# Recurrent layer: sixth and seventh modulation block ahead of the inverse, the later ones moved forward

## The diff under test

Block 5 (the sixth) is run between the transposes and the key scores of group B, block 6 between the first output product of group A's recurrence and the first round of the inverse. The blocks 7 to 11 take the places that are left: 7 and 8 end the rounds one and two, 9, 10 and 11 stand between the two products of the rounds three to five. Before, round one ended with 5, round two with 6, round three held 7 and ended with 8, rounds four and five held 9 and 10, and 11 came behind the last round.

```diff
@@ pe_bscores
             for t in range(2):
                 pe_turn(f"vb{t}", [cv(8 + h)[:, t * P:(t + 1) * P] for h in range(4)])
+            pe_ada(5)
             for n, o in (("kkb", 4), ("qkb", 0)):
@@ pe_mix
             pe_decay()
             pe_bscores()
             pe_chunk_out(0)
+            pe_ada(6)
             for k in range(1, 6):
                 pe_lx("gdn", k, 0, MASKED2, XI2)
                 if k < 4:
                     pe_chunk_in(k)
-                else:
-                    pe_ada(k + 5)
-                if k == 3:
-                    pe_ada(7)
+                if k > 2:
+                    pe_ada(k + 6)
                 pe_xlx("gdn", k, 0, LX2, XT2)
                 if k < 4:
                     pe_chunk_out(k)
-                    pe_ada((5, 6, 8)[k - 1])
-            pe_ada(11)
+                if k < 3:
+                    pe_ada(k + 6)
             pe.wait_ge(vector_done, at("gdn ready"))
```

## What the kernel has to compute

```python
def chunk_gated_delta_rule(q, k, v, beta, g):
    ...
    decay = jnp.exp(jnp.where(causal, gc[..., :, None] - gc[..., None, :], -jnp.inf))
    kb = k * beta[..., None]
    amat = jnp.where(strict, jnp.einsum('bhncd,bhnsd->bhncs', kb, k) * decay, 0.0)
    rhs = jnp.concatenate([v * beta[..., None], kb * jnp.exp(gc)[..., None]], -1)
    sol = lax.linalg.triangular_solve(amat, rhs, left_side=True, lower=True, unit_diagonal=True)
    ...
def second_block(x, c, ctx, c_ctx, w_ada, b_ada, ...):
    for layer in range(DEPTH):
        mod_l = (jax.nn.silu(c) @ w_ada[layer] + b_ada[layer])[:, None, :]
        mod_c = jax.nn.silu(c_ctx) @ w_ada[layer] + b_ada[layer]
        ...
```

## Where the time went without the edit

| | |
|---|---|
| median of 3 executions | 1970.29 us (1969.9 to 1972.29) |
| profiled execution, its own time | 1969.74 us |
| span of the profile | 1967.9 us, mean granted TensorE clock 0.996 |
| TensorE matmul busy | 1928.8 us (98%) |
| VectorE busy | 1229.5 us (62%) |
| ScalarE busy | 391.8 us (20%) |
| chain that ended last | PE 89%, DVE 9%, ACT 1%, issue 1% |

### Its profile

How to read it: one execution, slowest core, us unless ns; L and a number is a source line. 1 busy time by engine, 2 the same in 40 slices (tenths; PEclk the granted TensorE clock), 3 DMA queues, 4 the chain that set the end, 5 groups by cost and what they waited for, 6 DMA issues and landing times.

```text
span 1967.9 us, 26200 instructions
## 1 busy us (share of the span) xinstructions
PE 1928.8 (98%) x11386; PEld 1373.9 (70%) x11386; DVE 1229.5 (62%) x1736; ACT 391.8 (20%) x813; POOL 34.2 (2%) x65
## 2 busy tenths in 40 slices
PE   8999999999999999999999999999999999999998
PEld 7786669944675896448854558888884466669973
DVE  4555748775547687735425876455555767836776
ACT  3323020000315100032113733111110112321110
POOL 0000000000000000000000000000000000000000
PEclk8999999999999999999999999999999999999999
DMA  6435855654443555532151011222223452224442
GB/s 253 181 144 211 342 209 193 219 230 160 180 184 122 210 208 223 206 129 103 74 213 44 1 43 68 94 92 91 86 86 149 173 221 108 86 87 171 172 168 89
DMA packets 27363, 296.24 MB, mean 151 GB/s; under 512 B 3232, under 2 KB 3648, under 8 KB 10352
## 3 DMA queue, kind: packets, MB, share of 16 engines
q1 hardware_dynamic: 19728, 261.83, 35.2%
q0 software_dynamic: 7520, 32.74, 4.7%
HBM read 293.48 MB, written 1.08 MB: 150 GB/s over the span
## 4 chain that ended last, share of the span: by engine, by line
PE 89%; DVE 9%; ACT 1%; issue 1%; DMA 0%; SPq 0%; DVEq 0%; ACTq 0%
PE bank L347 87%; DVE small L884 1%; PE bank L710 1%; DVE arena L905 1%; PE bank L808 0%; DMA X<-in_x 0%; DVE arena L721 0%; DVE arena L506 0%; DVE arena L664 0%; DVE arena L879 0%; DVE arena L898 0%; ACT arena L842 0%; DVE arena L1133 0%; ACT arena L2563 0%; DVE arena L620 0%
## 5 line engine op out<-in xcount | busy, mean ns | idle before, releaser
L347 PE MATMUL bank<-arena 64*64 64x64 f32 (+8 forms) x4592 | 644.2, 321 | 12.8 <-DVE arena L506 2.4
L347 PEld LDWEIGHTS bank<-arena 128*128 128x128 f32 (+3 forms) x4592 | 439.4, 168 | 197.5 <-issue 157.6
L347 PE MATMUL bank<-HT,ring 128*128 128x128 f32 (+1 forms) x2400 | 395.0, 324 | 3.7 <-DVE arena L2854 1.3
L347 PEld LDWEIGHTS bank<-HT,ring 128*128 128x128 f32 x2400 | 351.1, 191 | 43.5 <-issue 12.0
L347 PE MATMUL bank<-ring,arena 128*128 128x512 f32 (+1 forms) x594 | 261.4, 593 | 0.0
L347 PEld LDWEIGHTS bank<-ring,arena 128*128 128x128 f32 (+1 forms) x594 | 111.5, 190 | 135.6 <-issue 135.2
L347 PE MATMUL bank<-ring,HT 128*128 128x512 f32 (+1 forms) x480 | 189.4, 552 | 1.0 <-ACT HT L2063 0.8
L347 PE MATMUL bank<-arena,ring 128*128 128x128 f32 (+4 forms) x1158 | 187.2, 322 | 0.0
L347 PEld LDWEIGHTS bank<-arena,ring 128*128 128x128 f32 (+3 forms) x1158 | 165.4, 189 | 15.1 <-issue 2.0
L347 PEld LDWEIGHTS bank<-ring,HT 128*128 128x128 f32 x480 | 85.4, 190 | 97.8 <-issue 94.6
L347 PE MATMUL bank<-HT,arena 128*128 128x128 f32 (+2 forms) x800 | 126.7, 322 | 0.0
(11 more groups left out here) (335 smaller groups left out, 1595.9 us busy)
## 6 DMA issues: line engine op xcount, KB each, us to landing
ring<-in_W SPq DMA_DIRECT2D x111, 2048.0 KB, 7.8
arena<-in_adaT POOLq DMA_DIRECT2D x36, 512.0 KB, 5.2
arena<-in_W SPq DMA_DIRECT2D x5, 2048.0 KB, 11.6
ring<-in_W SPq DMA_DIRECT2D x6, 1536.0 KB, 8.8
ring<-in_W SPq DMA_DIRECT2D x4, 1024.0 KB, 9.2
arena<-in_rel POOLq DMA_DIRECT2D x1, 2048.0 KB, 11.0
arena<-in_rpb POOLq DMA_DIRECT2D x1, 2048.0 KB, 9.5
arena<-gate_rows POOLq DMA_DIRECT2D x1, 2048.0 KB, 15.6
```

The costliest lines, as they stand in the source:

```text
L347: return nc.tensor.matmul(out_, lhsT, rhs, start=start, stop=stop, skip_group_check=True)
```

## Expected

It took TensorE as nearly always busy; 2.32 + 1.38 - 1.86 = 1.84 us earlier after round four, of which VectorE can use 1.31 us, so about 1.3 us on the path. Forecast 1969.4 us, within 1967.0 and 1972.0 us.

## Timing with the edit

The kernel needs nearly the same time, 0.13% more.

The changed kernel took 1972.53 us (median of 20 executions, 1970.25 to 1977.56) against 1970.22 us (1965.73 to 1973.74) for the kernel before: a ratio of 1.0013, 95% interval 1.0007 to 1.0019. It is slower by 2.3 us, which is little, but clear of noise, and in the other direction than forecast.

A forecast was written before the change was run, and what follows sets the result against it.

The forecast's parts named there:

- The local gain: Up to the end of the unrolled inverse: about 1.3 us gained on the path, 0.5 us if the clock falls all the same.
- two waits of TensorE filled: Ahead of the inverse: the waits before the key scores (1.23 us) and the first product (1.09 us) go, 2.32 us.
- the fall at 189 us avoided: First round of the inverse: without a TensorE pause the clock stays up, 6.01 instead of 7.39 us, another 1.38 us.
- one more block paid: Up to the end of the fourth round TensorE runs six modulation blocks instead of five, giving back 1.86 us.
- VectorE able to use 1.31 us: Before VectorE takes the fourth round's result: it idles only 1.31 us, so it can use that much of 1.84 us.
- What the blocks left behind: Before the end of the inverse: what else the blocks leave becomes a TensorE wait of some 2.6 us.
- The risk that the forecast named: Before the end of the inverse: the longer wait lowers the clock, costing 1.38 us; with 0.5 us gained, 1971.2 us.

## Afterwards

### Why the prediction was wrong

The main cause of the measured 2.3 us is that TensorE's clock falls to 0.50, the lower of its two levels (1.2 instead of 2.4 GHz), behind waits that come after the change; the change's own work isn't the cause. The change gained 1.35 us up to the end of the inverse. It gave 1.45 us back at 239 us, where the clock fell behind a wait of the recurrence, and lost 1.7 us more at 1708 us, where it fell in an attention step whose instructions hadn't been touched. Sum: -1.35 + 1.45 + 1.7 = +1.8 us, one profiled execution of either kernel against the other, counted from the transposes of the keys just ahead of the change; a second pair of profiles gave +2.0 us.

- **The local gain was right.** The forecast was 1.3 us up to the end of the inverse: two waits of TensorE filled, the fall at 189 us avoided, one more block paid, and VectorE able to use 1.31 us. Measured: 1.35 us. TensorE no longer paused up to round five of the inverse, the first round took 6.08 us instead of 7.39 us, and VectorE's idle 1.31 us were used up. What the blocks left behind did become a wait, of 2.53 us against the forecast 2.6 us.
- **The step that failed: the gain was carried to the end as if the clock stayed up and nothing behind changed.** The forecast counted the avoided fall, 1.38 us, as gained for good. In both profiles of the changed kernel a fall came 50 us later, behind a wait of 1.58 us in the recurrence that the old order has as well and passes at full clock, and its products took 3.40 instead of 1.96 us. With idle products (of a constant, which nobody reads) in the two waits that the change had lengthened, the fall at 241 us stayed (3.32 us). So it doesn't hang on those waits. Without any fall the new places are worth next to nothing, by an estimate: the old order with idle products at its front, which had none there, took 71.08 us from the transposes of the keys to those behind the recurrence, 1.09 us of it for products that missed their place, so 70.0 us; the new order without its fall would take 71.40 - 1.44 = 70.0 us.
- **The risk that the forecast named was the right mechanism with the wrong place and less than half the size.** It had one fall, behind the longer wait before the end of the inverse, for 1.38 us, and a time of 1971.2 us. A fall there was seen in one of the three profiles of the new order in which that wait was not filled. The usual ones were at 239 and 1708 us. Taking all terms as measured, 1970.2 - 1.35 + 1.45 + 1.7 = 1972.0 us, against 1972.53 us.
- **The late fall comes without any block being moved, and goes with the wait ahead of it.** With idle products in the changed kernel's wait of 1.6 us ahead of that attention step the fall at 1708 us was gone, and from the end of the recurrence to the end of the kernel it took 1716.9 us, as before the change, instead of 1718.5 to 1718.7. With the old order and nothing but two idle products ahead of the last layer, which delayed the attention by 0.4 us, the fall appeared, and that stretch took 1719.0 us. With the old order and idle products at its front it appeared too, and the kernel was slower by 0.09% (0.00 to 0.18%); but there a chance wait of 0.59 us lay in between. So a shift in time can decide which of the waits of 1 to 2.5 us cost something. That a shift is also how the change itself brought the late fall is argued, not shown: in the first pair of profiles the attention step comes 1455.2 us behind the transposes that follow the recurrence in either order, and counted from the transposes of the keys the new order puts all of that later by only 0.1 us there and 0.5 us in the second pair.

A page bears on this. The Trainium skill, "TensorE: Matmul & The Clock Gate", section "What's actually happening", says that the watch on the engine's activity runs freely and isn't started anew by a kernel. The traces agree in so far as one wait of 1.6 us is free in the old order and is followed by products that take 1.5 us longer when the work comes 0.4 us later. That both profiles of either kernel have their falls behind the change at the same products does not follow from it.

What stays open: how often each fall comes in the executions without a profile. The profiled executions of the changed kernel, with both falls, took 1970.25 and 1970.80 us, below its medians of 1972.53 and 1972.05 us, so what its usual execution has beyond them is not seen; a start that differs from one execution to the next is one candidate. The runs with idle products, 11 executions each, have intervals of about 0.09% to either side, so their times alone can't separate effects of 1.5 us; the attribution rests on the profiles, one or two for each kernel, which doesn't exclude chance. That the fall at 239 us depends on timing alone was not tried by itself. The median time after filling the wait of 1.6 us ahead of the attention step, 1970.99 against 1970.19 us, agrees with the cause, but doesn't prove it.

### What to carry to other kernels

Where TensorE is 98% busy, an avoided fall of its clock is not a gain to count on, since the fall may come back behind a later wait that is in the kernel anyway; count what the waiting engines save without it, here next to nothing. Compare the stretch, the rest and the list of falls over at least two profiles before a change of 0.1% is put down to what was edited: a delay of 0.4 us ahead of the last layer made what follows 2 us longer here, as much as the edit. If a wait can't be shortened, filling it with products that nobody reads is a test, and here took 1.7 us away from the stretch behind it.

### What the runs showed of the hardware

With two idle products that shifted the work behind them by 0.4 us, the same 20 products took 1.5 us longer (4.47 instead of 3.01 us) 107 us later, at the lower clock. The engine was busy for 98% of the span, yet the clock fell behind single waits of 1.09 us (at 189 us), 1.58 us (at 239 us) and 1.60 us (at 1707 us), and waits of 1.58 and 1.60 us for the same work left it at 1.00 in the kernel before. In none of eight profiles were there more than two falls between 180 and 1900 us, and the two profiles of one kernel had them there at the same products; in the first 20 us they did not (mean clock 0.74 and 0.83 before, 0.91 and 0.83 after).
